# A hybrid decoder block: the channel mixer's column blocks reordered from 4, 8, 8, 8, 8, 8 to 8, 8, 8, 8, 8, 4

**Profiler page.** One profiled execution on the slowest core, in us unless ns is written; L12 is line 12 of the kernel. 1 busy time (PEld: TensorE's weight loads), 2 busy tenths in 40 slices (PEclk: granted clock), 3 DMA queues, 4 the chain that ended last, 5 costly groups with the idle time before them and its releaser, 6 DMA issues.

```text
span 1760.2 us, 27867 instructions; the slowest of 8 cores (1753.5 to 1760.2 us)
## 1 busy us (share of the span) xinstructions
PE 1716.9 (98%) x9130; PEld 891.7 (51%) x9130; DVE 863.6 (49%) x1330; ACT 487.4 (28%) x891; POOL 617.8 (35%) x615
## 2 busy tenths in 40 slices
PE   7899899999999999998999999999999999999997
PEld 6788555544444444443444444444444444444666
DVE  3432255532222222148745765674584575533675
ACT  4533003211111111122122222222232232246555
POOL 1389612111111113433222332342243233257333
PEclk9999999999999999999999999999999999999998
DMA  8765554734433336833544555454555454565523
GB/s 200 157 118 104 95 84 95 143 68 82 84 72 72 72 72 121 190 84 61 100 74 77 93 90 96 74 90 77 96 96 94 76 93 87 96 105 98 86 73 121
DMA packets 69114, 170.30 MB, mean 97 GB/s; under 512 B 23792, under 2 KB 30064, under 8 KB 68976
## 3 DMA queue, kind: packets, MB, share of 16 engines
q0 software_dynamic: 36864, 134.37, 43.7%
q1 hardware_dynamic: 31296, 33.36, 6.6%
q10 hardware_dynamic: 816, 0.79, 0.1%
HBM read 290.17 MB, written 12.65 MB: 172 GB/s over the span
## 4 chain that ended last, share of the span: by engine, by line
PE 92%; DMA 3%; DVE 2%; issue 1%; ACT 1%; SPq 1%; POOL 0%; POOLq 0%; DVEq 0%; ACTq 0%
PE bank L542 43%; PE bank L761 18%; PE bank L958 6%; PE bank L873 6%; PE bank L755 6%; PE bank L810 5%; PE bank L788 5%; PE bank L581 2%; DMA big<-x_ph 2%; DVE big L1694 1%; DMA big<-wflat 1%; DMA big<-u_way 0%; SPq L1952 0%; SPq L1967 0%; DVE big L1784 0%
## 5 line engine op out<-in xcount | busy, mean ns | idle before, releaser
L542 PE MATMUL bank<-big 128*128 128x512 bf16 (+5 forms) x4372 | 801.8, 343 | 7.5 <-DMA big<-u_way 4.7
L542 PEld LDWEIGHTS bank<-big 128*128 128x128 bf16 x4372 | 417.3, 99 | 376.8 <-issue 15.7
L761 PE MATMUL bank<-big 128*128 128x512 bf16 x1440 | 331.4, 381 | 7.0 <-DVE big L1786 7.0
L1392 ACT ACTIVATE big<-bank 128x512 f32<-128x512 f32 x228 | 135.8, 597 | 397.2 <-PE bank L761 311.3
L761 PEld LDWEIGHTS bank<-big 128*128 128x128 bf16 x1440 | 141.2, 98 | 178.8 <-issue 10.4
L1014 POOL DMA_DIRECT2D big<-wflat x253 | 140.4, 562 | 211.8 <-PE bank L542 101.4
L1100 POOL TENSOR_TENSOR big<-big 128x512 bf16<-128x512 f32 x32 | 40.4, 1263 | 270.0 <-DVE big L1680 270.0
L958 PE MATMUL bank<-big 128*128 128x384 bf16 (+1 forms) x768 | 119.0, 308 | 0.0
L1158 POOL TENSOR_TENSOR big<-big 128x512 f32<-128x512 f32 x64 | 80.6, 1268 | 102.7 <-DVE big L1751 80.9
L755 PE MATMUL bank<-big 128*128 128x512 bf16 x512 | 110.8, 379 | 0.0
L788 PE MATMUL bank<-big 128*128 128x512 bf16 x480 | 110.0, 379 | 0.0
(11 more groups left out here) (151 smaller groups left out, 1564.9 us busy)
## 6 DMA issues: line engine op xcount, KB each, us to landing
big<-wflat POOLq DMA_DIRECT2D x254, 512.0 KB, 7.5
big<-x_ph SPq DMA_DIRECT2D x16, 528.0 KB, 14.5
big<-x_res SPq DMA_DIRECT2D x16, 512.0 KB, 5.0
out<-big SPq DMA_DIRECT2D x8, 768.0 KB, 3.6
u_way<-big SPq DMA_DIRECT2D x8, 264.0 KB, 3.5
big<-u_way SPq DMA_DIRECT2D x64, 33.0 KB, 3.3
v_way<-big SPq DMA_DIRECT2D x8, 256.0 KB, 4.3
big<-v_way SPq DMA_DIRECT2D x64, 32.0 KB, 3.2
```

What stands on the lines that cost most here:

```text
L542: r = e.matmul(out, lhsT=l, rhs=rh, start=(i == 0), stop=(i == n - 1))
L761: r = e.matmul(abank(u, m)[:, :], lhsT=w[:, k, :], rhs=xs[:, k, :], start=False, stop=(k == nk(u) - 1), skip_group_check=True)
L1392: e.activation(out=to[m], in_=abank(u, m)[:, :], func=AF.Copy).then_inc(done, 1)
```

**Timings so far.**

| | before |
|---|---|
| median of 3 runs | 1762.6 us (1762.14 to 2064.31) |
| profiled execution, its own time | 1761.78 us |
| span of its slowest core | 1760.2 us |
| TensorE (PE) busy | 1716.9 us, 98% |
| VectorE (DVE) busy | 863.6 us, 49% |
| ScalarE (ACT) busy | 487.4 us, 28% |
| GpSimd (POOL) busy | 617.8 us, 35% |
| granted TensorE clock, by core | 0.992 to 0.993 of full speed |
| chain that ended last | TensorE 92%, DMA 3%, VectorE 2% |

**Task.**

```python
    u = (glu_v + bv) * jax.nn.sigmoid(glu_g + bg)
    v = causal_depthwise_conv(u, conf_dw_w[i]) + conf_dw_b[i]      # 31 taps
    v = jax.nn.silu(layernorm(v, conf_ln_g[i], conf_ln_b[i]))
...
    h = h + jnp.einsum("bsd,de->bse", m, w_o[i])
    n2 = rmsnorm(h, g_ffn[i])
    f = jax.nn.silu(jnp.einsum("bsd,df->bsf", n2, w_gate[i])) * jnp.einsum("bsd,df->bsf", n2, w_up[i])
    h = h + jnp.einsum("bsf,fd->bsd", f, w_down[i])
    n3 = rmsnorm(h, g_ple[i])
    ple = jnp.einsum("bse,ed->bsd", p[i].astype(h.dtype), w_ple_proj[i])
    h = h + jax.nn.sigmoid(jnp.einsum("bsd,de->bse", n3, w_ple_gate[i])) * ple
    return rmsnorm(h, g_final)
```

**Modification.** The blocks become 8, 8, 8, 8, 8, 4. The classical projection of the first block goes, five down projections run by seven products, and the last one, of four columns, is classical. The sum over the first half's squares moves from behind group 20 to behind group 26 of that projection, the one over the second half from gate group 1 to 6, with ScalarE's and VectorE's parts moved to match. In the mixer before it the convolutions of columns 0 and 1 move from j = 3 to j = 4, those of columns 2 and 3 to j = 5, and that of column 7 from before to behind the ac groups of j = 0. Core of the diff:

```diff
-BLOCKS = [4, 8, 8, 8, 8, 8]
+BLOCKS = [8, 8, 8, 8, 8, 4]
-CB = {0: 0, LASTB: 1}
+CB = {LASTB: 0}
...
-            us += [("d", 4 * (b - 1) + i) for i in range(4)]
+            us += [("d", 4 * b + i) for i in range(4)]
...
         for j in range(3, NJ):
             for h in range(NP):
                 gg(j, h)
+            if j in (4, 5):
+                conv_b(2 * j - 8)
             for h in range(NP):
                 gv(j, h)
-            if j == 3:
-                conv_b(0)
-            conv_b(j - 2)
+            if j > 3:
+                conv_b(2 * j - 7 if j < 6 else j - 2)
         conv_b(6)
...
             if j == 0:
                 e.wait_ge(gv_dve, 32)
-                conv_b(7)
...
                 mm(e, bank[3 + h][:, 0:n], [(w[:, kc, :], xg8[:, kc, qs, ts]) for kc in range(16)]).then_inc(ac_full, 1)
+            if j == 0:
+                conv_b(7)
             e.wait_ge(*loaded(("ab", j)))
...
-            elif u == 2:
-                ks = (prod1, prod2, prod6, prod5, prod7)
...
-            if 1 < u < NU - 1:
+            if 0 < u < NU - 1:
                 prod1(u + 1, 0)
                 prod1(u + 1, 1)
...
-                if b == LASTB and gi == 20:
+                if b == LASTB and gi == 26:
                     e.wait_ge(f_s21, NPAIR)
                     e.wait_ge(d_acc, 16)
                     e.matmul(bank[0][:, :], lhsT=ones, rhs=accd[:, half[0]], start=True, stop=True).then_inc(n_ss, 1)
...
-                if g == 1:
+                if g == 6:
                     e.wait_ge(f_f21, FC[NU - 1][1])
                     e.wait_ge(d_acc, 32)
                     e.matmul(bank[7][:, :], lhsT=ones, rhs=accd[:, half[1]], start=True, stop=True).then_inc(n_ss, 1)
...
-                loads_after(("gv", j + 1))
+                loads_after(("gv", min(j + 2, 7)))
...
-                for q in range(8):
+                for q in range(KC * BLOCKS[LASTB] // 16):
                     loads_after(("fd", (LASTB, q)))
...
-                if tt and c == 6:
+                if tt and c == 3:
                     e.wait_ge(n_ss, 3)
...
-                if g == 2:
+                if g == 7:
                     e.wait_ge(n_ss, 4)
...
-                if g == 3:
+                if g == 7:
                     e.wait_ge(n_inv, 4)
```

More of the change, by code:

```diff
@@ L447, in released @@
         if b not in CB:
-            return w_p, WP[3, UI["d", 4 * (b - 1) + q // 2], q % 2]
+            return w_p, WP[3, UI["d", 4 * b + q // 2], q % 2]
         n = 16 // BLOCKS[b]
@@ L473, in _products @@
                 first = UNITS[u][0] == "d" and UNITS[u - 1][0] == "p"
-                ks = [(k, u) for k in ((6, 5, 7) if u == 1 else (1, 2, 6, 5, 7) if u == 2 else (5, 6, 2, 7) if first else (2, 6, 5, 7))]
-                if 1 < u < NU - 1:
+                ks = [(k, u) for k in ((6, 5, 7) if u == 1 else (5, 6, 2, 7) if first else (2, 6, 5, 7))]
+                if u < NU - 1:
                     ks.append((1, u + 1))
@@ L505, in wpair @@
         if kind == "d":
-            w = wt(("fd", (s // 4 + 1, 2 * (s % 4) + m)), 16)
+            w = wt(("fd", (s // 4, 2 * (s % 4) + m)), 16)
             return w[:, 0:4, :], w[:, 4:8, :], w[:, 8:12, :], w[:, 12:16, :]
@@ L513, in wl @@
         if kind == "d":
-            return [loaded(("fd", (s // 4 + 1, 2 * (s % 4) + m)))]
+            return [loaded(("fd", (s // 4, 2 * (s % 4) + m)))]
         return [loaded((("fg", "fu")[m], 2 * s + i)) for i in range(2)]
@@ L793, in prod2 @@
                 e.wait_ge(o_dve, 29 + m)
-            elif u == UI["p", BLK0[1] // 2]:
-                e.wait_ge(fd_dve, 29 + m)
             else:
@@ L831, in prod5 @@
                 e.wait_ge(a_s1, 2)
-            elif u == UI["p", BLK0[1] // 2]:
-                e.wait_ge(fd_dve, 31 + m)
             else:
@@ L911, in tensor_program @@
                 for i in range(4):
-                    unit(UI["d", 4 * (b - 1) + i])
+                    unit(UI["d", 4 * b + i])
                 continue
@@ L1136, in gpsimd_program @@
                 e.wait_ge(f_s11, s + 1)
-                if s == sa and b == 1:
-                    e.wait_ge(fd_full, 32)
-                elif s == sa and b:
+                if s == sa and b:
                     e.wait_ge(w_p, WP[4, u - 1, 1])
@@ L1150, in gpsimd_program @@
             if b in CB:
-                if b < LASTB:
-                    for q in range(KC // (16 // nblock)):
-                        loads_after(("fd", (b, q)))
                 continue
@@ L1160, in gpsimd_program @@
             for i in range(4):
-                u = UI["d", 4 * (b - 1) + i]
+                u = UI["d", 4 * b + i]
                 if u == UI["d", 0]:
-                    e.wait_ge(fd_dve, 32)
+                    e.wait_ge(o_dve, 32)
                 for m in range(2):
@@ L1314, in scalar_program @@
                 sig_b(j, h)
+            if j in (4, 5):
+                evict_b(2 * j - 8)
             umask(j)
-            if j == 3:
-                evict_b(0)
-            evict_b(j - 2)
+            if j > 3:
+                evict_b(2 * j - 7 if j < 6 else j - 2)
         evict_b(6)
@@ L1401, in scalar_program @@
         for u, (kind, s) in enumerate(UNITS):
-            if u == 2:
-                for m in range(2):
-                    snap(u, m, 1, n1, f_n1, f_f11)
             if kind == "p":
@@ L1412, in scalar_program @@
                 silu(n3[0], u, f_c22, f_s22)
-            if u + 1 < NU and u != 1:
+            if u + 1 < NU:
                 for m in range(2):
@@ L1761, in fsum12 @@
             ks = slice(k0, k0 + 2)
-            n = 2 * b + 1 + k0 // 2
+            n = 2 * b + 3 + k0 // 2
             pa, pz = UI["p", BLK0[b] // 2], UI["p", BLK0[b] // 2 + 3]
@@ L1776, in fsum4 @@
             e.wait_ge(f_f12, FC[pz][1])
-            e.wait_ge(a_s2, 2 * b + 2)
+            e.wait_ge(a_s2, 2 * b + 4)
             e.wait_ge(w_p, WP[3, pz, 1])
@@ L1869, in vector_program @@
                 e.wait_ge(fd_full, g + 1)
[L1870 to L1873, removed]
+                if gi == 0:
+                    uz = UI["d", 4 * b - 1]
                     for done in (f_f11, f_f12, f_f21, f_f22):
@@ L1876, in vector_program @@
                 e.tensor_tensor(out=hs, in0=hs, in1=bank[dbank[g % 4]][:, :], op=ALU.add).then_inc(fd_dve, 1)
-                if b == 0 and gi == 20:
-                    wsum12(UI["p", sz])
         def add_ple(g, c, ts, tn):
```

**After the run.** The kernel now needs 0.71% more time.

The changed kernel takes 1775.45 us (median), the kernel before 1762.76 us in the same comparison. The ratio is 1.0071, with a 95% interval of 1.0059 to 1.0083: slower by 12.7 us, though TensorE has 32 matmuls fewer to do. The profiled execution took 1775.42 us; its slowest core spans 1773.8 us. Executions in which a whole die ran at a lower clock are left out of every ratio.

A forecast was written before the change was run, and what follows sets the result against it. TensorE was taken to bound the kernel wherever the change acts. Matmuls -6.9, tail +18, convolution -4.7 and +1.5, third unit -0.5 sum to +7.4 us: 1770 us, range 1760 to 1778 us.

The forecast's parts named there:

- The matmuls saved: Down projections: two classical parts go (27.6 us each), a fifth seven-product projection comes (48.4 us); 32 matmuls fewer, -6.9 us.
- 0.5 us saved at the third unit: Third unit of the blocks: its odd case goes, which saves about 0.5 us.
- The tail, +18 us: Behind the last projection: TensorE waits for squares at group 26's sum, then the fourth gate group, 17 us plus 1 us.
- the 1 us: Last projection's tail: 1 us more until the sigmoid table is loaded and the first piece added.
- The convolution, -4.7 + 1.5 = -3.2 us: Mixer: placed later, the convolution no longer waits for its transfer, -4.7 us; the first ab group waits for evictions, +1.5 us.
- The estimate of 1.5 us for the wait behind the last convolution: Mixer: the first ab group, right behind the last convolution, waits for its evictions, +1.5 us.
- The way named to the other side: Tail: GpSimd and ScalarE pass squares early enough to hide half of 18 us, convolution's gain whole: 1759 us; no separate chance.

**Why the prediction was right in the main and where it missed.**

**The main cause.** The changed kernel is slower because its last down projection became too short to hide the work behind it. GpSimd adds up 32 squares at 1.40 us each, and starts 9.8 us after the projection does, behind its last product and 7.5 us of issuing weight loads. Two square buffers tie ScalarE to that pace, and VectorE evicts no gate bank before the last square. With 256 matmuls (55 us) all of it was hidden; with 128 (27.6 us) TensorE waited 8.4 us at the sum of the first half and 6.0 us for the gate banks. With only these adds cut to 8 of 512 columns the kernel took 1763.8 us and not 1775.4 us, and the two waits fell to 3.0 and 2.2 us.

**The matmuls saved, -6.9 us: right.** 32 matmuls fewer at 0.216 us. From TensorE's 835.5 us to the last projection the kernel before took 727.9 us, the changed one (from 835.7 us) 748.4 us. That is 20.4 us more for the fifth seven-product projection less the classical one, where 48.4 - 27.6 - 0.5 = 20.3 us were forecast, with 0.5 us saved at the third unit, whose products had a special order before.

**The tail, +18 us: right in mechanism, 1.6 us too small.** The prediction said that TensorE would wait for the squares, first at the sum behind group 26 and then at the fourth gate group: 17 us, and 1 us more for the sigmoid table and the first piece. It put the fourth gate group 54.5 us after the projection's start, and it came at 54.05 us; the 1 us doesn't show up to there. With its own length that group ended 19.6 us later than it would have without waits. The waits themselves were shorter, 14.4 us, because part of that time TensorE worked at half clock: after each wait the granted clock was 0.50, 1.2 GHz, which cost 4.8 us, 2.8 of them in the fourth gate group, behind the point up to which the prediction had counted. This term was not in the sum. The Trainium skill, "TensorE: Matmul & The Clock Gate", Part 1, says that the throttled state is the default and that activity releases it. The trace agrees: it shows 0.50 in the matmuls right after both waits and 1.00 in those that follow.

**The convolution, -4.7 + 1.5 = -3.2 us: the step that failed.** The prediction took the 4.7 us that TensorE had waited for the transfer as won, and looked at no other engine. But GpSimd writes each column's tap matrices in turn, and those of the later columns only after the first convolution is evicted and squared. Moving the convolutions later let the transfer of column 7 land in time and made GpSimd start later (its wait grew from 6.7 to 13.9 us). The matrices of column 6 were then done at 178.1 us and not at 169.6 us, and TensorE waited 4.0 us for them and 2.0 us for evictions (1.2 us before). Nor were the 4.7 us whole: the last matrix of column 7 had been written only 0.5 us before that wait ended, so that an estimated 2 us could have been won. With this part of the change alone the kernel took 1762.7 us, ratio 1.0005 (0.9995 to 1.0014): nothing gained. The estimate of 1.5 us for the wait behind the last convolution was good (1.4 us).

**The sum.** +7.4 us were forecast, +12.7 us measured (+13.6 us between the slowest cores of the profiled executions). Of the 6.2 us between 7.4 and 13.6 about 3 are the convolution's gain that didn't come, and 1.6 are in the tail, where the half clock was not counted. Another 0.8 us is at the very end: from the start of the last gate group to the end of the span the kernel before took 39.2 us on every core, the changed one 39.7 to 40.0 us. No run tells why. The range, 1760 to 1778 us, held 1775.4 us. The way named to the other side, that half of the tail would hide behind the gate groups and the convolution's gain stay whole, did not happen: the fourth group started 0.9 us after the last square was done.

**What stays open.** With the adds cut short 5.2 us of waits remain, and the kernel is at the level of the one before, not 6.9 us below it. Waits and clock in that tail explain 7 us of this. How much of the tail's loss each of the two (7.5 us of loads ahead of the adds, 1.4 us per add) causes by itself wasn't separated. With the adds cut short and the loads issued one behind each add the kernel took 1766.3 us: the wait at the sum was gone, but TensorE then waited 7.0 us at the first gate group for its weights. In the changed kernel these land 33.1 us after the projection starts, and TensorE could use them after 28.5 us (27.65 + 0.86), so that an estimated 5 us of wait would stand there even with GpSimd's adds at no cost. Putting the convolution back within the changed kernel gave 1773.5 to 1775.6 us in five executions and 1795 us or more in four; the five are no slower than the changed kernel, so the move gained nothing there either.

**What to carry to other kernels.**

When a stage of matmuls is made shorter, list what the other engines do in its shadow and sum it up from the row of each, from the moment at which each can start. The stage can't get shorter than the longest of these sums: 128 matmuls went, 27.6 us, and the fourth gate group came only 11.7 us earlier. A reduction fed through two buffers runs at the pace of its slowest engine. When a statement is moved to end one wait, follow what the other engines take from it: the later convolution kept GpSimd idle for 13.9 and not 6.7 us. And look for the wait that ends just ahead of the one to be removed, since the page names only the last: with the adds cut short the weights had landed 0.5 us before they were needed, and with the loads spread as well they were what TensorE waited for.

**What the runs showed of the hardware.**

- GpSimd added two 128x512 fp32 tiles in 1.27 us, 1.40 us from one to the next, where VectorE took 0.69 us to add two of this size, one of them in PSUM. The Trainium skill, "GPSIMD Engine Reference", section 4.1, puts GpSimd at about half of VectorE's speed for operations with two inputs. The trace agrees roughly (1.27/0.69 = 1.8).
- Waits of TensorE of 8.4, 6.0 and 7.0 us were each followed by half clock (0.50), and so was one of 3.05 us; behind one of 2.16 us it ran at full clock, in the same run. Length alone does not decide it: in the run with the loads spread, the gate group behind a wait of 3.83 us ran at full clock on one core (2.76 us) and the same group behind one of 3.39 us at half clock on another (5.28 us). A wait may thus cost more than its own length: the two of the changed kernel, 14.4 us, cost 4.8 us more on its slowest core.
- Weight loads of 512 KB (in bf16) came in at about 165 GB/s. In the changed kernel, with 14 issued together, the eighth landed 30.7 us after the first was issued; with one issued behind each short add it was 30.4 us (1589.29 to 1619.70 us). Both are longer than the projection of 27.6 us which they were to be hidden behind.
